# Attention scores from split operands in three fp32r products, and one joined product in the samples' delta rule

**Profile.** The page is one execution under the profiler, slowest core; times in us unless marked ns, Lnnn a source line. Parts: engine busy times, 40 slices in busy tenths (PEclk is TensorE's granted clock), DMA queues, the critical chain, the costliest instruction groups (busy, mean ns, idle before and its releaser), DMA issues.

```text
span 3036.0 us, 65178 instructions
## 1 busy us (share of the span) xinstructions
PE 2811.7 (93%) x28261; PEld 2548.9 (84%) x28261; DVE 1547.2 (51%) x2708; ACT 1006.7 (33%) x1866; POOL 372.5 (12%) x410
## 2 busy tenths in 40 slices
PE   8997887888999899899999999989899999999998
PEld 8997766665666656789999999878899899999997
DVE  3565455554555534355344444766645554345655
ACT  3102343322444433353222222444432232223333
POOL 1132223220000033220000000111110010000000
PEclk9998778766999799899999999999999999999999
DMA  3111000001000177342122222323231821223344
GB/s 124 42 44 44 4 4 4 4 5 69 10 10 1 43 220 224 110 146 77 63 67 66 70 66 68 116 85 118 91 83 63 56 70 63 70 70 98 125 132 142
DMA packets 96463, 225.15 MB, mean 74 GB/s; under 512 B 27505, under 2 KB 50450, under 8 KB 95538
## 3 DMA queue, kind: packets, MB, share of 16 engines
q1 hardware_dynamic: 88498, 197.71, 22.0%
q0 software_dynamic: 7680, 23.28, 2.4%
HBM read 213.50 MB, written 7.45 MB: 73 GB/s over the span
## 4 chain that ended last, share of the span: by engine, by line
PE 49%; DVE 5%; ACT 3%; issue 1%; DMA 1%; POOL 0%; ACTq 0%; DVEq 0%; POOLq 0%
PE ps L227 44%; PE ps L2370 3%; ACT ds_split L2417 2%; DVE ds_split L2573 1%; DMA ds_raw<-w_mlp_dram 1%; PE ps L2310 1%; DVE ds_y L2585 1%; DVE ds_x L2594 1%; PE ps L2300 1%; ACT ds_rl L2531 1%; DVE ds_rl L2740 1%; PE ps L2290 0%; DVE ds_h L2607 0%; DVE ds_y L2746 0%; DVE ds_y L2667 0%
## 5 line engine op out<-in xcount | busy, mean ns | idle before, releaser
L227 PE MATMUL ps<-ds_u,ds_split 128*128 128x358 f32 (+1 forms) x4608 | 778.8, 329 | 28.5 <-DVE ds_y L2746 14.0
L227 PEld LDWEIGHTS ps<-ds_u,ds_split 128*128 128x128 f32 x4608 | 760.5, 190 | 39.5 <-issue 19.3
L227 PE MATMUL ps<-ds_h,ds_split 128*128 128x358 f32 (+1 forms) x4608 | 777.8, 329 | 7.7 <-DVE ds_y L2746 5.0
L227 PEld LDWEIGHTS ps<-ds_h,ds_split 128*128 128x128 f32 x4608 | 761.3, 190 | 16.3 <-DVE ds_split L2573 10.9
L2417 ACT CAST ds_split<-ds_raw 128x1024 fp32r<-128x1024 f32 x279 | 292.3, 1048 | 583.0 <-PE ps L227 562.9
L2573 DVE TENSOR_TENSOR ds_split<-ds_raw,ds_split 128x1024 fp32r<-128x1024 f32 x279 | 343.3, 1231 | 198.7 <-ACT ds_split L2417 198.7
L2746 DVE TENSOR_TENSOR ds_y<-ds_y,ps 128x358 f32<-128x358 f32 (+1 forms) x336 | 171.8, 524 | 231.6 <-PE ps L227 230.1
L2531 ACT ACTIVATE ds_rl<-ds_rl 128x358 f32<-128x358 f32 (+1 forms) x192 | 96.6, 503 | 508.9 <-DVE ds_rl L2740 508.9
L227 PE MATMUL ps<-h,in_split 128*128 128x358 f32 (+1 forms) x1440 | 241.3, 329 | 13.8 <-DVE h L400 13.8
L227 PEld LDWEIGHTS ps<-h,in_split 128*128 128x128 f32 x1440 | 237.0, 190 | 15.5 <-issue 12.2
L2740 DVE SCALAR_TENSOR_TENSOR ds_rl<-ps,ds_rstd 128x358 f32<-128x358 f32 (+1 forms) x192 | 101.6, 529 | 274.3 <-PE ps L227 265.2
(11 more groups left out here) (377 smaller groups left out, 3434.0 us busy)
## 6 DMA issues: line engine op xcount, KB each, us to landing
ds_raw<-w_mlp_dram SPq DMA_DIRECT2D x256, 512.0 KB, 3.4
sa_C<-pool_dram SPq DMA_DIRECT2D x128, 144.0 KB, 3.1
sa_C<-pool_dram POOLq DMA_DIRECT2D x128, 144.0 KB, 3.3
ds_raw<-w_out_dram SPq DMA_DIRECT2D x24, 512.0 KB, 3.5
in_raw<-w_in_dram SPq DMA_DIRECT2D x20, 512.0 KB, 3.5
z<-xc_dram SPq DMA_DIRECT2D x2, 1432.0 KB, 10.5
ds_x<-xc_dram POOLq DMA_DIRECT2D x16, 179.0 KB, 3.5
y_dram<-ds_x SPq DMA_DIRECT2D x2, 1432.0 KB, 11.3
```

What stands on the lines that cost most here:

```text
L227: last = self.nc.tensor.matmul(out, w[:, a, k, m], rhs[:, b, rk, at:at + c], start=(start and n == 0), stop=(stop and n == 2))
```

**Timings so far.**

| what | value |
| --- | --- |
| time, median of 3 (lowest to highest) | 3052.77 us (3044.44 to 3060.81) |
| the profiled execution's own time, and its span | 3037.69 us, 3036.0 us |
| TensorE matmul busy over the span | 2811.7 us (93%) |
| 676 to 712 us (samples' delta rule): TensorE busy, granted clock | 36.0 of 36 us, 0.50 |
| 712 to 724 us (end of the recurrence): TensorE busy, granted clock | 3.91 of 12 us, 0.50 |
| 724 to 738 us (first projections): TensorE busy, granted clock | 14.0 of 14 us, 0.77 |
| 738 to 752 us (projections, first scores): TensorE busy, granted clock | 12.68 of 14 us, 1.00 |
| 760 to 1040 us (prompt attention): TensorE, DVE, ACT busy | 255.4, 146.9, 113.9 of 280 us |
| 760 to 1040 us: granted clock by 40 us | 0.90 0.87 0.92 0.89 0.94 0.87 0.91 |

**Computes.**

```python
# rwkv7_mix, one token of one head; S is the state (64 x 64)
sa = einsum('bhvk,bhk->bhv', S, kk_t)
S = S * w_t[:, :, None, :] - sa[..., None] * (kk_t * a_t)[:, :, None, :] + v_t[..., None] * k_t[:, :, None, :]
...
# mla_attend_prompt; the kernel forms per-head keys of 64 + 32 elements
s = where(key_pos <= q_pos, (q . k) * SM_SCALE, -inf)
p = softmax(s)
out = p @ v
```

**Patch.** Queries and keys of the prompt are each split into an fp32r head (QH, KH) and a remainder (QL, KL). A tile of scores is the sum of three fp32r products, QH KH, QH KL and QL KH. The block on the diagonal is no longer a product of its own: its 128 keys stay in the pieces of up to 512 columns, and the causal mask is added behind. ACT casts the query heads, POOL subtracts for QL, DVE subtracts for KL straight from PSUM. QH, the queries and the room for keys lie where the recurrence's tiles were, and the first three projection jobs of the first pair and the load of the rotary table are issued inside the recurrence stage. In the samples' part the two products over 32 rows each, (k, masked v) and (b, masked w), become one over 64 rows; ACT copies two more 32 x 512 pieces to a joined tile for it.

```diff
+JOBS = [("rest", 0, 0)] + [("q", e, half) for e in range(2) for half in range(2)] + [("k", 0, 0), ("k", 0, 1), ("v", 0, 0), ("v", 0, 1)]
+NJ, EARLY_JOBS = len(JOBS), 3
+FIRST_BANKS = (2, 4, 5, 6, 7, 0, 1, 3, 2)
+REST = slice(8 * P, TP)
...
-            masked = [[tiles[3 * (2 * q + e):3 * (2 * q + e) + 3] for e in range(2)] for q in range(2)]
+            masked = [[tiles[4 * q + e] for e in range(2)] for q in range(2)]
+            both, early, late = tiles[3], row(2), row(3)
...
+                    sp.wait_ge(g["y_inside"].sem, g["y_inside"].at(N_BLOCKS))
+                    sp.dma_start(rope[:, :, :], io["rope"]).then_inc(self.counter("rope_in").sem, 16)
...
-                            bm, vm, wm = ([masked[p % 2][e][n] for e in range(2)] for n in range(3))
+                            m = masked[p % 2]
                             for e in range(2):
-                                mm(ps[rr(e), 2, :], wg[c, e, p, HD:P], bm[e][c, :], start=True, stop=True)
+                                mm(ps[rr(e), 2, :], wg[c, e, p, HD:P], m[e][c, :], start=True, stop=True)
                             for e in range(2):
-                                mm(ps[rr(e), 4 + p, :], kt[c, 2 * p + e, :], vm[e][c, :], start=True, stop=False)
-                            for e in range(2):
-                                end = mm(ps[rr(e), 4 + p, :], bt[c, 2 * p + e, :], wm[e][c, :], start=False, stop=False)
+                                end = mm(ps[rr(e), 4 + p, :], both[HD:P, HD * (2 * p + e):HD * (2 * p + e + 1)], m[e][HD:P, :], start=True, stop=False)
                             end.then_inc(g["s_prod"].sem, 1)
...
+                    pe.wait_ge(self.counter("pair_w").sem, self.counter("pair_w").at(16))
+                    pe.wait_ge(g["s_state"].sem, g["s_state"].at(3))
+                    for n in range(EARLY_JOBS):
+                        self.pair_products(z, pair_w, JOBS[n], FIRST_BANKS[n]).then_inc(self.counter("proj").sem, 1)
                     wait("o_out", B_FULL - 1)
                     turn_o(B_FULL)
...
+                                if i == B_FULL and bank >= 2:
+                                    copy(both[row(bank), :], ps[row(1), bank, :])
                                 end = copy(to[0:w, :, :], ph(bank, w))
...
-                                for to, of in zip(masked[p % 2][e], (bt[c, 2 * p + e, :], vt[c, 2 * p + e, :], wg[c, e, p, 0:HD])):
-                                    end = tt(to[c, :].rearrange("p (b k) -> p b k", b=DB), of.unsqueeze(1).to_broadcast([CH, DB, HD]), seq, ALU.mult)
+                                for at, of in ((c, bt[c, 2 * p + e, :]), (early, vt[c, 2 * p + e, :]), (late, wg[c, e, p, 0:HD])):
+                                    end = tt(masked[p % 2][e][at, :].rearrange("p (b k) -> p b k", b=DB), of.unsqueeze(1).to_broadcast([CH, DB, HD]), seq, ALU.mult)
                             end.then_inc(g["s_masked"].sem, 1)
...
+    def pair_products(self, z, w, job, bank):
+
+        mm, ps = self.nc.tensor.matmul, self.ps
+        wq, wk, wv = pair_weights(w)
+        what, e, half = job
+        cols = slice(512 * half, 512 * half + 512)
+        if what == "rest":
+            C = REST.stop - REST.start
+            for e in range(2):
+                for k in range(3):
+                    mm(ps[:, bank, C * e:C * e + C], wq[:, k, e * P:e * P + P], z[:, Z_Q + k, REST], start=(k == 0), stop=(k == 2))
+            for k in range(2):
+                mm(ps[:, bank, 2 * C:3 * C], wk[:, k, :], z[:, Z_KV + k, REST], start=(k == 0), stop=(k == 1))
+            for k in range(2):
+                end = mm(ps[0:N_META, bank, 2 * P:3 * P], z[:, Z_KV + k, 0:N_META], wv[:, k, :], start=(k == 0), stop=(k == 1))
+        elif what == "q":
+            for k in range(3):
+                end = mm(ps[:, bank, :], wq[:, k, e * P:e * P + P], z[:, Z_Q + k, cols], start=(k == 0), stop=(k == 2))
+        elif what == "k":
+            for k in range(2):
+                end = mm(ps[:, bank, :], wk[:, k, :], z[:, Z_KV + k, cols], start=(k == 0), stop=(k == 1))
+        else:
+            for j in range(4):
+                at = N_META + P * (4 * half + j)
+                for k in range(2):
+                    end = mm(ps[:, bank, P * j:P * j + P], z[:, Z_KV + k, at:at + P], wv[:, k, :], start=(k == 0), stop=(k == 1))
+        return end
...
+                            pe.wait_ge(g["k_low"].sem, g["k_low"].at(K_JOBS * p + k_jobs(n)))
                         elif n == 8:
                             pe.wait_ge(g["proj_out"].sem, g["proj_out"].at(1))
-                        cols = slice(512 * half, 512 * half + 512)
-                        if what == "rest":
-                            for e in range(2):
-                                for k in range(3):
-                                    mm(ps[:, bank, C * e:C * e + C], wq[:, k, e * P:e * P + P], z[:, Z_Q + k, REST], start=(k == 0), stop=(k == 2))
-                            for k in range(2):
-                                mm(ps[:, bank, 2 * C:3 * C], wk[:, k, :], z[:, Z_KV + k, REST], start=(k == 0), stop=(k == 1))
-                            for k in range(2):
-                                end = mm(ps[0:N_META, bank, 2 * P:3 * P], z[:, Z_KV + k, 0:N_META], wv[:, k, :], start=(k == 0), stop=(k == 1))
-                        elif what == "q":
-                            for k in range(3):
-                                end = mm(ps[:, bank, :], wq[:, k, e * P:e * P + P], z[:, Z_Q + k, cols], start=(k == 0), stop=(k == 2))
-                        elif what == "k":
-                            for k in range(2):
-                                end = mm(ps[:, bank, :], wk[:, k, :], z[:, Z_KV + k, cols], start=(k == 0), stop=(k == 1))
-                        else:
-                            for j in range(4):
-                                for k in range(2):
-                                    end = mm(ps[:, bank, P * j:P * j + P], z[:, Z_KV + k, queries(4 * half + j + 1)], wv[:, k, :], start=(k == 0), stop=(k == 1))
-                        end.then_inc(g["proj"].sem, 1)
+                            pe.wait_ge(g["k_low"].sem, g["k_low"].at(1))
+                        self.pair_products(z, w, JOBS[n], 7 if p else FIRST_BANKS[n]).then_inc(g["proj"].sem, 1)
...
-                            pe.wait_ge(g["q_rot"].sem, g["q_rot"].at(5 * p + 5))
+                            low = g["kpe_low_pool" if p else "kpe_low"]
+                            pe.wait_ge(low.sem, low.at(1))
+                            pe.wait_ge(g["q_low"].sem, g["q_low"].at(5 * p + 5))
+                            pe.wait_ge(g["k_low"].sem, g["k_low"].at(K_JOBS * p + K_JOBS))
                             pe.wait_ge(g["proj_out"].sem, g["proj_out"].at(NJ * p + NJ))
-                        q, keys, to = QT[0:96, p % 2, e, queries(b)], KT[:, p % 2, e, :], own_banks(b, e)
-                        full = P * (b - 1)
-                        for at in range(0, full, 512):
-                            c = min(512, full - at)
-                            mm(to[0:n, at:at + c], q, keys[:, FIRST + at:FIRST + at + c], start=True, stop=True)
+                        to, meta = own_banks(b, e), meta_place(b, e)[0:n, 0:N_META]
+                        passes = [(of[0:96, p % 2, e, queries(b)], by[0:96, p % 2, e, :]) for of, by in ((QH, KH), (QH, KL), (QL, KH))]
+                        for at in range(0, P * b, 512):
+                            c = min(512, P * b - at)
+                            for i, (q, keys) in enumerate(passes):
+                                mm(to[0:n, at:at + c], q, keys[:, FIRST + at:FIRST + at + c], start=(i == 0), stop=(i == 2 and at + c < P * b))
                         if b:
-                            mm(to[0:n, full:full + P], q, keys[:, queries(b)], start=True, stop=False)
-                            mm(to[0:n, full:full + P], ident_r[:, :], causal_r[:, :], start=False, stop=True)
-                        end = mm(meta_place(b, e)[0:n, 0:N_META], q, keys[:, 0:N_META], start=True, stop=(b > 0))
+                            mm(to[0:n, P * (b - 1):P * b], ident_r[:, :], causal_r[:, :], start=False, stop=True)
+                        for i, (q, keys) in enumerate(passes):
+                            end = mm(meta, q, keys[:, 0:N_META], start=(i == 0), stop=(i == 2 and b > 0))
                         if b == 0:
-                            end = mm(meta_place(b, e)[0:n, 0:N_META], ident_r[:, 0:n], causal_r[:, 0:n], start=False, stop=True)
+                            end = mm(meta, ident_r[:, 0:n], causal_r[:, 0:n], start=False, stop=True)
                         end.then_inc(g["scores"].sem, 1)
...
-                    for n in range(NJ):
+                    for n in range(EARLY_JOBS, NJ):
                         project(0, n)
...
+                    def query_head(p, n):
+
+                        heads, cols = piece(n)
+                        act.wait_ge(g["q_rot"].sem, g["q_rot"].at(5 * p + n + 1))
```

(107 more changed lines are left out.)

30 lines of the change are left out of this document (15 added, 15 removed).

**Predicted.** TensorE was taken to set the time in samples and prompt attention. Samples 7, start 0, scores 5, minus 3 for softmax queues: some 9 us less, 3044 us predicted, range 3025 to 3061.

**Effect.** About level: a run takes 0.48% more time than it did.

The kernel became slower: 3066.76 us median of 19 executions (3056.96 to 3076.77) against 3052.77 us (3040.54 to 3064.01), ratio 1.0048 with a 95% interval of 1.0034 to 1.0063. The forecast was 3044 us and the other direction. The profiled execution of the changed kernel took 3067.43 us, near its median; that of the kernel before, 3037.69 us, was faster than all of its 19 timed executions, so the two traces differ by 30 us where the medians differ by 14. Both kernels scatter by some 20 us.

What follows compares the result with a forecast made beforehand.

Steps and rivals of the forecast that it cites:

- the start is worth about nothing, from 4 us gained to 5 lost: Start of prompt attention: early projections against later last turn and new tail; between 4 us gained and 5 lost.
- Filling the wait for the group norm: Start of attention: three early jobs fill TensorE's 7.20 us wait, but take some 13 us at half clock.
- The tail in front of the scores: Before the first scores: ACT casts query heads after evacuations, POOL subtracts four 512-column pieces behind it; some 6 to 7 us.
- The idle time lowers the clock: Slower case: added ACT and DVE work delays probabilities in most units, idle time lowers the clock; 3062 us, slower 0.15.
- The samples: Samples' part: one of two 32-row products goes, four records per pair; four pairs give back about 7 us.
- The scores: Attention scores: three fp32r passes, wide blocks gain, blocks 1 and 2 lose; about 5 us gained over 72 units.
- The 3 us given back in the softmax: Softmax queues in attention: ACT's casts and DVE's subtractions lie there and may give back 3 us of the gain.

Runs made afterwards that it cites:

- A run meant to hold the clock up to the first scores: Changed kernel with one DVE key subtraction earlier, plus 12 unused fp32 products of 512 columns behind the last projection; ratio 1.0029, 3058.19 us.

**Why the prediction was wrong.**

**The main cause.** The remainders of the first pair of heads stand between its projections and its first scores, and nothing hides them there. From the turn of the samples' outputs to the first scores ("the start") the kernel took 34.1 us before and 45.0 us with the change. Two kernels with one fp32 product for the scores of all pairs show what the remainders cost by themselves: where those of the first pair were computed and waited for, the start took 44.9 us and the whole 1.0024 of the kernel before; where they were not, 32.7 us and 0.9997, some 8 us less (1.5 to 15 us by the two intervals; each ratio is to the kernel before on the same chip). With the first pair's remainders and their two products taken away, and three fp32r products kept in the other pairs, the start took 32.2 us, and the whole went from 1.0048 of the kernel before to 0.9974 (0.9961 to 0.9987), some 22 us less. Of these the traces place 12.8 us in the start and 5 us in attention. How much of the 22 us belongs to the form of the first pair's scores and not to the wait for the remainders no run separates.

**The step that failed: "the start is worth about nothing, from 4 us gained to 5 lost".** It lost 10.9 us. Filling the wait for the group norm with three early projections worked: the last turn no longer waited, and what lies ahead of the waits at the end of the start took 28.3 instead of 33.3 us. The tail in front of the scores was put at 6 to 7 us of POOL's work, and a wait of 6.85 us for it is there. But there were two waits, 9.84 and 6.85 us, where the kernel before waited 0.77 us. The first, 9.84 us, had no term in the forecast: the last projection reuses the bank of the first, whose keys DVE subtracts only behind all rotations. DVE's subtractions, counted only among the softmax's work, stand in this chain too, with 2.38 and 3.20 us. Letting DVE take that one subtraction earlier merged the waits into one of 15.0 us and brought the start to 41.8 us, the time to 1.0032, for DVE then ended last. The second oversight lies behind it: POOL's subtraction did not run beside DVE, it stopped it. In the changed kernel's timeline of DVE (start, length):

```profile
739.28 0.68 DVE L1726 TENSOR_TENSOR z<-z,pa_rope 32x512 f32<-32x512 f32 x1
740.00 2.74 DVE L1727 TENSOR_TENSOR z<-z,pa_rot 32x512 f32<-32x512 f32 x1
742.77 2.75 DVE L1725 TENSOR_TENSOR pa_rot<-z,pa_rope 32x512 f32<-32x512 f32 x1
745.53 0.68 DVE L1726 TENSOR_TENSOR z<-z,pa_rope 32x512 f32<-32x512 f32 x1
```

and of POOL:

```profile
739.48 5.49 POOL L1811 TENSOR_TENSOR pa_KL<-pa_E_wide,pa_KH 32x1040 fp32r<-32x1040 f32 x2 [39.41 <-ACT pa_KH L1679]
```

Two operations of 0.68 us took 2.75 us each while POOL worked, 4.1 us on the chain that ends in the first scores. This subtraction of POOL is for the second and fourth pair; the kernel without the first pair's remainders still ran it there and lost the same 4.1 us.

**"The idle time lowers the clock": named as the way to the other side, at 3062 us.** The time came out near that price by luck: the idle time was to come from delayed probabilities, and in attention it did not grow (31.3 and 31.5 us). What the traces show is a clock that had fallen ahead of the first scores. The changed kernel in stretches (busy time of TensorE, its weight loads, DVE, ACT, POOL; granted clock, DMA share, GB/s):

```profile
729.50:745.00 15.50, 10.54 (x36) 5.57 (x36) 15.08 (x16) 10.14 (x20) 5.49 (x2) 1.00 0.43 152
745.00:760.50 15.50, 3.77 (x17) 3.53 (x17) 7.36 (x11) 3.65 (x10) 5.19 (x5) 0.50 0.13 43
760.50:792.50 32.00, 27.41 (x90) 21.93 (x91) 10.74 (x29) 8.00 (x21) 0.00 (x0) 0.50 0.00 1
792.50:847.50 55.00, 51.97 (x415) 38.62 (x414) 36.00 (x91) 28.25 (x80) 5.73 (x5) 1.00 0.04 13
```

and the kernel before:

```profile
747.00:754.00 7.00, 4.27 (x18) 2.71 (x18) 3.99 (x11) 4.44 (x13) 0.00 (x0) 1.00 0.29 94
754.00:768.00 14.00, 12.83 (x50) 10.50 (x51) 4.13 (x9) 3.34 (x10) 0.00 (x0) 0.51 0.00 0
768.00:829.50 61.50, 58.03 (x426) 40.12 (x424) 35.53 (x97) 27.57 (x79) 0.00 (x0) 1.00 0.03 12
```

Before, the first scores ran at 2.4 GHz and 14 us at 1.2 GHz followed. With the change TensorE had stood still in most of the 15 us ahead of them, its clock had fallen, and 32 us of attention ran at 1.2 GHz. With the first pair's remainders and their products left out there were 4 and then 13.5 us:

```profile
741.00:748.00 7.00, 3.81 (x7) 1.77 (x7) 2.24 (x3) 1.53 (x6) 0.32 (x1) 0.51 0.03 13
748.00:755.00 7.00, 3.16 (x17) 2.11 (x17) 4.96 (x14) 4.10 (x9) 0.00 (x0) 0.98 0.00 0
755.00:768.50 13.50, 12.18 (x45) 8.93 (x43) 3.66 (x7) 3.00 (x9) 0.00 (x0) 0.50 0.00 0
```

The Trainium skill, "TensorE: Matmul & The Clock Gate", section "What's actually happening", says that the low clock is the default and activity releases it; this trace agrees, 0.50 behind the two waits and 1.00 behind 792.5 us. That the start is what costs the 18 us more at half clock is not shown. Of these, 7.5 us lie in the first pair of heads, up to the first scores of the second (13.8 against 6.3 us), and 10.6 us in the later three. The kernel with one fp32 product in all pairs and the first pair's remainders kept also began its scores at half clock, behind the same waits, and lost 10.9 us in the first pair; the attention of before lost 11.0 us there in another trace. And a part of the loss is chance: in the kernel before and with the samples' part alone, whose attention is the same, half clock took 26.7 and 38.2 us of attention. In the four kernels with three products in all pairs and the waits in front of them it was 44.8, 46.2, 45.5 and, with four more products at each border between pairs, 51.7 us.

**The samples gave what was said.** About 7 us were forecast; 35.69 became 28.85 us, and the joined product alone brought 0.9981 of the kernel before (0.9961 to 1.0001): the trace shows the gain, the time alone would not be clear of no change.

**The scores gave what was said, too.** About 5 us of work were forecast; TensorE's work in attention at full clock went from 241.0 to 236.7 us (busy time times granted clock, summed over half microseconds). In the later three pairs the three products pay: with one fp32 product in the first pair and its remainders left out, three fp32r products in the others took 3038.9 us and one fp32 product there as well 3047.0 us. In the first pair they do not seem to: with its remainders still waited for, one fp32 product in all four pairs brought 1.0024 against 1.0048 with three, though the intervals overlap.

**The 3 us given back in the softmax did not appear.** Idle time in attention was 31.3 us before and 31.5 us after; ACT's casts and DVE's subtractions of the later pairs fit beside TensorE's work.

**What stays open.** Samples -6.8, start +10.9, work -4.3 and half clock +9.5 us make some +9 us, and 14 were measured; between executions the clock and the recurrence move each trace by more than the rest. The +9.5 us are 45.5 us, the mean of 44.8, 46.2 and 45.5, against 36.0 us, the mean of the four traces with fp32 products in all pairs (26.7, 38.2, 40.2 and 39.0); chance moves this term most. Why the clock comes back later in the first pair with three products (32 to 33 us in four traces) than with one (13.5 to 25.5 us in five) was not settled. The idle start alone does not explain it, as the kernel with that start and one product had 25.5 us. A run meant to hold the clock up to the first scores left 4.7 us of idle time behind its filling, and the clock fell there.

**What to carry to other kernels.**

A split into head and remainder costs little where it runs beside other work and lengthens the chain where nothing runs yet: write down the chain of the first use apart from the steady state, each engine in program order and each bank with its last reader, and see whether the first piece can do without it. Keep work for later pieces on another engine out of that stretch, where it can hold up the engine that the first piece needs. Price an idle stretch of TensorE with the half clock that may follow it, not by its own length alone. When stages scatter from execution to execution, split TensorE's time into work, half clock and idle time before comparing two traces; work and idle time repeated within a microsecond or two here, the half clock did not.

**What the runs showed of the hardware.**

A DVE operation with two operands in SBUF that begins while a POOL subtraction is under way ends only behind it; one that began earlier is not lengthened. The second pair of the changed kernel, DVE:

```profile
810.76 1.11 DVE L1725 TENSOR_TENSOR pa_rot<-z,pa_rope 32x512 f32<-32x512 f32 x1
811.88 0.68 DVE L1726 TENSOR_TENSOR z<-z,pa_rope 32x512 f32<-32x512 f32 x1
812.60 1.65 DVE L1727 TENSOR_TENSOR z<-z,pa_rot 32x512 f32<-32x512 f32 x1
...
818.78 1.38 DVE L1737 TENSOR_TENSOR pa_KL<-ps,pa_KH 64x512 fp32r<-64x512 f32 x2
```

and POOL:

```profile
809.99 1.32 POOL L1818 TENSOR_TENSOR pa_QL<-z,pa_QH 96x512 fp32r<-96x512 f32 x1 [2.98 <-ACT pa_QH L1628]
812.08 1.61 POOL L1818 TENSOR_TENSOR pa_QL<-z,pa_QH 96x512 fp32r<-96x512 f32 x1 [0.77 <-ACT pa_QH L1628]
819.28 1.27 POOL L1818 TENSOR_TENSOR pa_QL<-z,pa_QH 96x512 fp32r<-96x512 f32 x1 [5.59 <-ACT pa_QH L1628]
```

The first and the third operation of the rotation began under POOL and took 1.11 and 1.65 us instead of 0.68. The second began 0.2 us ahead of POOL and kept its 0.68 us, while POOL's operation took 1.61 instead of 1.27 us. The subtraction for the keys has one of its operands in PSUM; the second of its two pieces lay wholly under a POOL operation, and the two took 1.38 us, as they do without POOL (0.68 us each). The third and fourth pair show the same. The Trainium skill, "SBUF — State Buffer", section "SBUF: two separate sides", says that the port pair that VectorE and GpSimd share is an exclusive lock, which whichever operation starts first has for its whole length, and that a DVE operation with two SBUF inputs takes part in it against a GpSimd operation that reads SBUF, as these subtractions do; the trace agrees.

Identical stages did not repeat: the first sample product came anywhere from 674.4 to 686.6 us in nine traces with almost the same recurrence, and an unchanged attention took 298.8 and 309.1 us in two, with 26.7 and 38.2 us lost to half clock.
